# Attention queries and gates stored by token residue mod 4, and the d=1 band on the vector engine

**Profiler page.** One profiled execution on the slowest core, in us unless ns is written; L12 is line 12 of the kernel. 1 busy time (PEld: TensorE's weight loads), 2 busy tenths in 40 slices (PEclk: granted clock), 3 DMA queues, 4 the chain that ended last, 5 costly groups with the idle time before them and its releaser, 6 DMA issues.

```text
span 1006.3 us, 20364 instructions; the slowest of 8 cores (996.2 to 1006.3 us)
## 1 busy us (share of the span) xinstructions
PE 888.1 (88%) x5792; PEld 470.6 (47%) x5792; DVE 567.8 (56%) x816; ACT 612.0 (61%) x966; POOL 493.5 (49%) x606
## 2 busy tenths in 40 slices
PE   1599999999999999899998888787999989699996
PEld 1144445444454454454543445454656656444342
DVE  4157375565554754765625415777577466556666
ACT  3156457466565574565555558778788888634443
POOL 4114445356146254453451658778798898500000
PEclk9799999999999999999998989879999999999999
DMA  7994524215125034141123444665776360269997
GB/s 158 169 199 114 152 65 127 83 54 158 43 70 155 29 90 127 43 162 46 59 85 97 132 129 95 156 165 146 161 210 164 105 172 23 77 227 317 306 306 284
DMA packets 126442, 137.32 MB, mean 136 GB/s; under 512 B 67072, under 2 KB 108544, under 8 KB 125824
## 3 DMA queue, kind: packets, MB, share of 16 engines
q1 hardware_dynamic: 106240, 107.45, 35.9%
q0 software_dynamic: 10112, 12.58, 8.1%
q10 hardware_dynamic: 9984, 15.99, 5.7%
HBM read 104.28 MB, written 42.21 MB: 146 GB/s over the span
## 4 chain that ended last, share of the span: by engine, by line
PE 61%; issue 9%; DVE 9%; DMA 9%; ACT 9%; ACTq 1%; POOL 1%; SPq 0%; DVEq 0%; POOLq 0%
PE pp L458 28%; PE pO L1374 10%; PE psc L1350 8%; PE pp L456 5%; ACT P L1404 4%; DMA zt<-x 3%; DVE CUM L879 2%; DMA yhl<-yh_scr 2%; PE pc L1577 2%; PE pc L1579 2%; DMA W_F<-w_in 1%; PE ptr L468 1%; DVE zt L1609 1%; DVE Mt L887 1%; DMA xt<-x 1%
## 5 line engine op out<-in xcount | busy, mean ns | idle before, releaser
L1404 ACT ACTIVATE P<-psc 128x1024 bf16<-128x1024 f32 (+2 forms) x128 | 115.0, 956 | 30.2 <-PE psc L1350 29.5
L1350 PE MATMUL psc<-qTb,kTb 64*128 64x128 bf16 (+1 forms) x936 | 109.5, 363 | 15.5 <-ACT P L1404 10.0
L1034 POOL TENSOR_TENSOR qdec<-QS,E 128x512 bf16<-128x512 f32 x32 | 42.2, 1320 | 154.1 <-ACT E L701 120.8
L1374 PE MATMUL pO<-P,V 128*128 128x128 bf16 (+1 forms) x752 | 102.8, 307 | 12.5 <-POOL P L1514 9.9
L1512 POOL TENSOR_SCALAR_AFFINE_SELECT P<-P 128x512 bf16<-128x512 bf16 x128 | 89.1, 699 | 28.5 <-ACT P L1404 28.4
L1026 POOL TENSOR_SCALAR stB<-stS,gt 128x128 bf16<-128x128 f32 x96 | 56.3, 602 | 79.8 <-DVE stS L933 79.7
L1374 PEld LDWEIGHTS pO<-P,V 128*128 128x128 bf16 x752 | 76.2, 127 | 38.2 <-issue 35.6
L1452 DVE TENSOR_TENSOR accF<-pO,acc 128x1024 f32<-128x1024 f32 x32 | 39.2, 1225 | 76.2 <-PE pO L1374 76.2
L1042 POOL TENSOR_TENSOR yh<-Y,SG 128x512 bf16<-128x512 f32 x32 | 50.2, 1599 | 61.7 <-ACT SG L634 61.7
L871 DVE CAST Vt<-pp 128x512 bf16<-128x512 f32 x32 | 21.3, 686 | 103.9 <-PE pp L456 103.7
L1350 PEld LDWEIGHTS psc<-qTb,kTb 64*128 64x128 bf16 x936 | 50.9, 124 | 55.9 <-issue 37.9
(11 more groups left out here) (150 smaller groups left out, 1842.4 us busy)
## 6 DMA issues: line engine op xcount, KB each, us to landing
zt<-x SPq DMA_DIRECT2D x32, 512.0 KB, 8.3
out<-zt SPq DMA_DIRECT2D x32, 512.0 KB, 5.3
xt<-x ACTq DMA_DIRECT2D x24, 512.0 KB, 5.5
V<-v_scr SPq DMA_DIRECT2D x14, 768.0 KB, 7.0
v_scr<-vst SPq DMA_DIRECT2D x32, 192.0 KB, 1.9
qk_scr<-qst SPq DMA_DIRECT2D x32, 128.0 KB, 1.8
qk_scr<-kst SPq DMA_DIRECT2D x32, 128.0 KB, 1.8
yh_scr<-yh SPq DMA_DIRECT2D x32, 128.0 KB, 4.6
```

Source lines behind the costliest of these rows:

```text
L1350: ins = e.matmul(out=t[:, hh, col:col + w], lhsT=kTb[s % 2][hp, ks], rhs=qTb[s % 2][hp, qs], start=True, stop=True)
L1374: ins = e.matmul(out=pO[G % 2][:, hh, oc], lhsT=vb[:, hh * 64:hh * 64 + 128], rhs=prob(gp)[:, hh, col:col + w], start=g in opens and n_ == ...
L1404: e.activation(out=cols_of(prob(g)[:], g), in_=cols_of(psc[ring_of_unit[g] % 2][:], g), func=AF.Exp, scale=0.125).then_inc(s_exp, 1)
```

**Old kernel.**

| | before |
|---|---|
| time, median of 3 (lowest, highest) | 1006.98 us (1005.15, 1007.5) |
| profiled execution: its own time, its span | 1008.11 us, 1006.3 us |
| span of the eight cores | 996.2 to 1006.3 us |
| TensorE, VectorE, ScalarE, GpSimd busy | 88%, 56%, 61%, 49% of the span |
| chain of waits, share by engine | TensorE 61%, issue 9%, VectorE 9%, DMA 9%, ScalarE 9%, GpSimd 1% |
| 128x512 band cuts on GpSimd (L1512, L1514) | 128 and 112 of them, mean 699 and 681 ns |
| VectorE, `pO` to `acc` (L1446); `pO` + `acc` (L1452) | 32 and 32 of them, mean 1892 and 1225 ns |

**Reference program.**

```python
hn = rmsnorm(x, mix_norm_w)
aq, ak, av, ag, hq, hf, hi, hg = split(hn @ w_in, 8)      # eight times 512 columns
aq, ak = partial_rotary(aq, positions), partial_rotary(ak, positions)   # 16 of 64 dims
# 8 heads of 64; three patterns: query t attends t, t-d, ..., t-w
for (w, d) in ((128, 1), (512, 4), (2048, 16)):
    o_d, m_d, l_d = band_attention(aq, ak, av, w, d)
attn = sum(exp(m_d - m) * o_d) / sum(exp(m_d - m) * l_d)
rec  = hgrn2_chunked(silu(hq), 1 - f, hi, log f)          # gated linear recurrence
mixed = concat(head_rmsnorm(attn) * silu(ag), head_rmsnorm(rec) * silu(hg))
out = rmsnorm(x + mixed @ w_out, final_norm_w)
```

**Patch.** Queries and attention gates of a supertile are stored in the order t mod 4, t div 4: the projections of `aq` and `ag` read the activations with a stride of four elements and write PSUM in one piece. The d=4 queries are then in one piece, the d=16 queries have a stride of 4 (before: 16), and the d=1 queries come in four runs of 32. Values of d=4 write `pO` in one piece, those of d=1 in four runs of 32 for each block. The rotary tables get a second copy in the new order. The band of d1 and p1 units is cut by a product with a 0/1 tile on VectorE instead of an `affine_select` on GpSimd. The third stage reads `yhl` with a stride of 4 as weights, and takes rows of x and of the output with a stride of 4.

```diff
--- before.py
+++ after.py
@@ -59,7 +59,9 @@
     k = np.arange(128)[:, None]
     q = np.arange(128)[None, :]
     c[:, C_TRI:C_TRI + 128] = (k <= q).astype(np.float32)
-    am = np.concatenate([(q <= k), (q >= k)], axis=1).astype(np.float32)
+
+    t = 4 * (q % 32) + q // 32
+    am = np.concatenate([(t >= k), (t <= k)], axis=1).astype(np.float32)
     c[:, C_AMASK:C_AMASK + 256] = am
     rst = np.ones(512, np.float32)
     rst[0::64] = 0.0
@@ -72,7 +74,7 @@
     NT = S // 128
     nc = bass.Bass("TRN2", target_bir_lowering=False)
     x_d = nc.dram_tensor("x", [S, D], F32, kind="ExternalInput").ap()
-    pos_d = nc.dram_tensor("pos", [128, S // 16], I32, kind="ExternalInput").ap()
+    pos_d = nc.dram_tensor("pos", [128, S // 8], I32, kind="ExternalInput").ap()
     win_d = nc.dram_tensor("w_in", [D, 4096], F32, kind="ExternalInput").ap()
     wout_d = nc.dram_tensor("w_out", [D, D], F32, kind="ExternalInput").ap()
     cst_d = nc.dram_tensor("cst", [128, NCST], F32, kind="ExternalInput").ap()
@@ -85,8 +87,11 @@
     yh_d = nc.dram_tensor("yh_scr", [4, 128, S], BF16, kind="Internal").ap()
     cs_t = nc.dram_tensor("cs_scr", [2, 8, S], F32, kind="Internal")
     cs_d = cs_t.ap()
+    csr_t = nc.dram_tensor("csr_scr", [2, 8, S], F32, kind="Internal")
+    csr_d = csr_t.ap()
     x_v = x_d.rearrange("(n j p) d -> n p j d", j=4, p=128)
-    out_v = out_d.rearrange("(n j p) d -> n p j d", j=4, p=128)
+    xr_v = x_d.rearrange("(n p j) d -> n p j d", j=4, p=128)
+    out_v = out_d.rearrange("(n p j) d -> n p j d", j=4, p=128)
     win_v = win_d.rearrange("(dc p) c -> p dc c", p=128)
     wout_v = wout_d.rearrange("(mc p) c -> p mc c", p=128)
     yh_v = yh_d.rearrange("h p t -> p h t")
@@ -173,9 +178,9 @@
         pkv = ps("pkv", [128, 4, 128], F32)
         po = [ps(f"po{i}", [128, 512], F32) for i in range(2)]
 
-        tp = [Y1[n // 2][:, (n % 2) * 256:(n % 2) * 256 + 256] for n in range(7)]
-        tpi = Y1[0].bitcast(I32)[:, 0:256]
-        cosc, sinc = LNR[0][:, 0:256], LNR[1][:, 0:256]
+        tp = [Y1[0][:], Y1[1][:], Y1[2][:], Y1[3][:], E2[0][:], E2[1][:], E1[1][:, 0:256]]
+        tpi = Y1[0].bitcast(I32)[:]
+        cosc, sinc = LNR[0], LNR[1]
         ph.close()
 
 
@@ -193,6 +198,8 @@
 
         stretch_tiles(0)
         V16 = sb("V16", [128, 16, 2, 192], BF16)
+        AM = sb("AM", [128, 256], F32)
+        msk1 = sb("msk1", [128, 2, 4, 128], BF16)
         wsum = sb("wsum", [128, 2, 64], BF16)
         Pa = [sb(f"Pa{i}", [128, 2, 512], BF16) for i in range(5)]
         Pp4 = sb("Pp4", [128, 2, 512], BF16)
@@ -305,7 +312,10 @@
         s_V1 = [sem(f"V1_{i}") for i in range(2)]
         s_sc = sem("sc")
         s_exp = sem("exp")
+        s_mskD = sem("mskD")
         s_mskP = sem("mskP")
+        s_AM = sem("AM")
+        s_msk1 = sem("msk1")
         s_pv = sem("pv")
         s_ev = sem("ev")
         s_sgl = [sem(f"sgl{i}") for i in range(2)]
@@ -370,15 +380,17 @@
 
             for k, t in enumerate((cosc, sinc)):
                 e.wait_ge(s_sin, k + 1)
-                e.dma_start(out=cs_d[k].rearrange("f (g i) -> g f i", g=16), in_=t).then_inc(s_cso, 16)
+                e.dma_start(out=cs_d[k].rearrange("f (g i) -> g f i", g=16), in_=t[:, 0:256]).then_inc(s_cso, 16)
+                e.dma_start(out=csr_d[k].rearrange("f (g i) -> g f i", g=16), in_=t[:, 256:512]).then_inc(s_cso, 16)
 
             def load_tables(st):
                 if st:
                     e.wait_ge(s_RO, 2 * st)
                 else:
-                    e.wait_ge(s_cso, 32)
-                for k, t in enumerate((COS, SIN)):
-                    e.dma_start(out=t, in_=bass.AP(cs_t, k * 8 * S + st * 512, [[0, 16], [S, 8], [1, 512]])).then_inc(s_cs, 16)
+                    e.wait_ge(s_cso, 64)
+                for k in range(2):
+                    for rows, of in ((slice(0, 64), csr_t), (slice(64, 128), cs_t)):
+                        e.dma_start(out=CS[rows, k, :], in_=bass.AP(of, k * 8 * S + st * 512, [[0, 8], [S, 8], [1, 512]])).then_inc(s_cs, 16)
 
             def rotated_out(st):
                 tsl = slice(st * 512, (st + 1) * 512)
@@ -454,6 +466,8 @@
                 for dc in range(8):
                     if k in ("V", "av"):
                         ins = e.matmul(out=pp[b][:], lhsT=act[:, dc, u * 128:(u + 1) * 128], rhs=W[k][:, dc, :], start=(dc == 0), stop=(dc == 7))
+                    elif k in ("aq", "ag"):
+                        ins = e.matmul(out=pp[b][:].rearrange("p (r m) -> p r m", r=4), lhsT=W[k][:, dc, u * 128:(u + 1) * 128], rhs=act[:, dc, :].rearrange("p (m r) -> p r m", r=4), start=(dc == 0), stop=(dc == 7))
                     else:
                         ins = e.matmul(out=pp[b][:], lhsT=W[k][:, dc, u * 128:(u + 1) * 128], rhs=act[:, dc, :], start=(dc == 0), stop=(dc == 7))
                 ins.then_inc(s_pj, 1)
@@ -679,6 +693,7 @@
 
             def first_values():
                 e.wait_ge(s_pj, gidx(NST - 1, "ak", 3) + 1)
+                e.dma_start(out=AM[:], in_=cst_d[:, C_AMASK:C_AMASK + 256]).then_inc(s_AM, 16)
                 load_v16(e, 0)
                 load_v1(e, 0)
 
@@ -743,8 +758,8 @@
             e.activation(out=lnA[:], in_=lbA[:], func=AF.Ln).then_inc(s_lnA, 1)
             x_evict(0, 3)
             e.wait_ge(s_tab, 9)
-            e.activation(out=cosc, in_=tp[5], func=AF.Sin, scale=-1.0, bias=CST[:, C_HPI:C_HPI + 1]).then_inc(s_sin, 1)
-            e.activation(out=sinc, in_=tp[4], func=AF.Sin).then_inc(s_sin, 1)
+            e.activation(out=cosc[:], in_=tp[5], func=AF.Sin, scale=-1.0, bias=CST[:, C_HPI:C_HPI + 1]).then_inc(s_sin, 1)
+            e.activation(out=sinc[:], in_=tp[4], func=AF.Sin).then_inc(s_sin, 1)
             e.wait_ge(s_lb, 2)
             for st in range(NST):
                 more = st + 1 < NST
@@ -1044,7 +1059,7 @@
             def rotate(st):
                 n = 4 * st
                 e.wait_ge(s_RT, 32 * (st + 1))
-                e.wait_ge(s_cs, 32 * (st + 1))
+                e.wait_ge(s_cs, 64 * (st + 1))
                 if st:
                     e.wait_ge(s_RO, 2 * st)
                     e.wait_ge(s_roo, 32 * st)
@@ -1120,9 +1135,25 @@
             s0 = r + d * 128 * j
             return slice(s0, s0 + d * 127 + 1, d)
 
+
         def queries(b, d, r, j, nb):
-            s0 = r + d * 128 * j - b * HB
-            return slice(s0, s0 + d * (128 * nb - 1) + 1, d)
+            if d == 16:
+                first, dims = 2048 * j + 128 * (r % 4) + r // 4, [[512, 4], [4, 32]]
+            elif d == 4:
+                first, dims = 512 * j + 128 * r, [[512, nb], [1, 128]]
+            else:
+                first, dims = 512 * (j // 4) + 32 * (j % 4), [[32 if j % 4 < 3 else 416, nb], [128, 4], [1, 32]]
+            return first - b * HB, [x for x in dims if x[1] > 1]
+
+        def query_ap(t, half, first, dims):
+            return bass.AP(t, half * HB + first, [[HB, 64]] + dims)
+
+        def like(flat, dims):
+            if len(dims) == 1:
+                return flat
+            if len(dims) == 2:
+                return flat.rearrange("p (a b) -> p a b", a=dims[0][1])
+            return flat.rearrange("p (a b c) -> p a b c", a=dims[0][1], b=dims[1][1])
 
         def score_blocks(g):
             s, kind, n, k = units[g]
@@ -1179,7 +1210,7 @@
             elif kind == "d4":
                 for i in range(2):
                     r = 2 * k + i
-                    o = slice(r, 512, 4)
+                    o = slice(128 * r, 128 * r + 128)
                     if n % 4:
                         res.append((at[s, "d4", n - 1, k], i * 256 + 128, 128, o, 4, (r, n - 1 - 3 * b)))
                     elif b:
@@ -1209,7 +1240,7 @@
             return units[g][1] not in ("p4", "p1")
 
         opens, closes, pv_after, last_use, msk_of = set(), set(), {}, {}, {}
-        n_pv = n_p = 0
+        n_pv = n_d = n_p = 0
         seen = {}
         for g in range(NU):
             if has_values(g):
@@ -1220,8 +1251,12 @@
                 for piece in pieces(g):
                     last_use[piece[0]] = n_pv
             pv_after[g] = n_pv
-            n_p += 1
-            msk_of[g] = (s_mskP, n_p)
+            if units[g][1] in ("d1", "p1"):
+                n_d += 1
+                msk_of[g] = (s_mskD, n_d)
+            else:
+                n_p += 1
+                msk_of[g] = (s_mskP, n_p)
         closes = set(seen.values())
         prob_prev, seen = {}, {}
         for g in range(NU):
@@ -1347,7 +1382,7 @@
                 for ks, qs, col, w in score_blocks(g):
                     for hh in range(2):
                         hp = slice(hh * 64, (hh + 1) * 64)
-                        ins = e.matmul(out=t[:, hh, col:col + w], lhsT=kTb[s % 2][hp, ks], rhs=qTb[s % 2][hp, qs], start=True, stop=True)
+                        ins = e.matmul(out=like(t[:, hh, col:col + w], qs[1]), lhsT=kTb[s % 2][hp, ks], rhs=query_ap(qTb[s % 2], hh * 64, *qs), start=True, stop=True)
                 ins.then_inc(s_sc, 1)
 
             def values(g):
```

(49 more changed lines are left out.)

**Estimate beforehand.** TensorE was taken to bound the first stage, ScalarE the second after the change. 1007 - 27 (second stage) + 14 (first-stage reads) - 4 (fewer GpSimd waits) gave 990 us, range 965 to 1035.

**Outcome.** New time over old: 1.0757, so slower.

The changed kernel takes 1083.79 us (median), against 1007.24 us for the kernel before in the same session: ratio 1.0757, 95% interval 1.0727 to 1.0787. It is 77 us slower, where 17 us faster was forecast.

A forecast was written before the change was run, and what follows sets the result against it.

The forecast's parts named there:

- if a pair shares one stream of reads: First stage, aq and ag matmuls: a lone stride-4 read costs about 0.24 us per 512 columns against 0.21, about 14 us more.
- The rival named in the prediction: First stage: each half reads alone, 512 matmuls take some 0.25 us longer each, time near 1110 us; slower had chance 0.25.
- The second stage: Strides taken out of score and value matmuls: second stage at about 252 us, 27 less, with ScalarE as the bound.
- fewer waits on GpSimd: GpSimd loses about 80 us of cuts; 4 us less in the sum for fewer waits on it.
- the 200 forecast: Second stage: TensorE's busy time falls from 244 to about 200 us.
- ScalarE's 230 us: Second stage: ScalarE's 230 us of work stay untouched, so it becomes the bound.
- The copy into `acc`: VectorE's copy into acc gets cheaper; no size given.
- VectorE, which the forecast kept below ScalarE: Second stage: products add to VectorE's 174 us, yet it stays below ScalarE; a product can queue behind an addition and norm.
- The product on VectorE: VectorE gains some 64 products of 0.6 to 1.2 us each, estimated from its other 1024-column work.
- Tables, DMA, third stage: Tables, DMA and the third stage together cost 3 us at most.

**Why the prediction was wrong.**

**The main cause.** The kernel became 77 us slower because the 512 projection matmuls of aq and ag read their activations with a stride of 4 elements (8 bytes), and such a read takes 0.451 us per 512 columns instead of 0.216. That lengthened the first stage by 92 us, against 16 won in the second. With contiguous reads put back and all else changed, the kernel took 994.1 us, 1.15% less than before; with the strided reads alone put into the kernel before it took 1096.0 us, 9% more.

**The step that failed.** The prediction had the right evidence, d4 score matmuls that took 0.9 ns a column at a stride of 4, and read it through an assumption: such matmuls run as pairs on two halves of the rows, and if a pair shares one stream of reads, a lone matmul pays half of it. That priced the first stage at 14 us more. The chip showed that halves don't share: a lone matmul over 128 rows takes 0.451 us / 512 = 0.88 ns a column, as one of a pair did. The rival named in the prediction (each half reads on its own) was what happened; it was given too small a chance, and the rows of before spoke against the sharing. Eight contiguous score matmuls of 256 columns took 0.61 us there, one alone 0.27, so one pair followed another after (0.61 - 0.27) / 3 = 0.11 us. That is 0.44 ns a column for each half, as much as a lone matmul takes (0.42), so each half was already read at the full rate. The Trainium skill, "SBUF — State Buffer", the note on cachelines under "Door 1: The DMA port swizzle", has lines of 16 bytes and says that two hits on a line are enough for full bandwidth. By that rule a stride of 8 bytes would be free and the change a gain. The traces agree with the line of 16 bytes (the time doubled from a stride of 8 bytes to one of 16, 0.451 to 0.90 us, and stayed at 0.92 for 32) and disagree with the two hits: at a stride of 8 bytes there are two hits, and the reads took 2.1 times as long.

**The rival's size.** 1110 us was named for the bad case, 26 us above what came. The price of 120 us on TensorE was sized rightly (0.25 us a matmul named, 0.235 measured), but about 30 us of it came back. In one supertile of the changed kernel that was read closely, 2.4 us of TensorE's waits for the recurrence were filled, and against the later supertiles of the kernel before another 1.8 to 2 us came back, where the granted clock was 1.00 instead of 0.98. The first stage grew by 92 us; with contiguous reads put back it was 88 us shorter again.

**The second stage.** Forecast: 27 us less, and 4 more for fewer waits on GpSimd. Measured: 15.9 less (286.5 to 270.6). The prices per matmul were right: d4 values 1.92 to 1.05 us for sixteen, d=16 scores 2.12 to 1.39. TensorE fell from 244.8 to 205.5 us busy, near the 200 forecast. What was mis-sized is the step from there to the end: the stage was expected to come near ScalarE's 230 us and stopped at 41 above it. The forecast of 252 counted from a stage that ended 8 us too early (279 instead of 286.5 us), so in the cut used here it asked for about 30 above. ScalarE waited nearly as long for d4 and d1 scores as before (27.3 us against 30.2), TensorE waited 26 us for exp to free a score tile (before: 12), and the granted clock was 0.85 against 0.91. The copy into `acc` did not become cheaper, as was forecast, but dearer (2007 ns against 1892). The chain of waits of the second stage, by line, first before and then after:

```profile
by line: PE pO L1374 34.2%; PE psc L1350 27.9%; ACT P L1404 12.6%; issue 10.8%; DVE accF L1452 2.6%; PE pO L1384 1.9%; ACT Pa L1404 1.6%; ACT Pp L1404 1.1%; ACT SQA L1413 1.0%; DVE acc L1446 0.9%; POOL P L1512 0.9%; ACT LNRb L1419 0.8%; POO
...
by line: issue 20.2%; PE pO L1411 16.9%; PE psc L1385 15.9%; DVE acc L1500 9.6%; ACT P L1441 9.4%; ACT Pa L1441 9.3%; DVE Y1b L1518 4.4%; DVE P L1490 3.6%; DVE accF L1507 2.2%; ACT LNRb L1456 1.7%; ACT SQA L1450 1.3%; PE pO L1421 1.2%; PE p
```

TensorE's matmuls for scores and values fell from 62% of it to 33%, and VectorE's copy, norm, product and addition came to hold 20%, some 54 us, where 3.5% are seen before. So VectorE, which the forecast kept below ScalarE by its busy time (222 against 229 us, as measured), still entered the path. The clock explains little of it: with contiguous reads put back in the projections, the granted clock of the second stage was 0.90, and the stage still took 268.0 us. Which of the rest holds it at 270 us was not isolated.

**GpSimd.** Four us were forecast for its fewer waits; with the d1 band put back on it the second stage was 282.6 us instead of 270.6 and the kernel 1100.2 instead of 1083.8. So without the move of the band the strides taken out of TensorE gave 4 us (286.5 to 282.6). That run had two burdens more than the kernel before: its cuts cost GpSimd some 12 us more, and VectorE's norm steps took 1170 ns instead of 887. That the band's move gave the other 12 us is therefore shown for this order of queries only. The product on VectorE cost 747 ns for 1024 columns, inside the 0.6 to 1.2 us estimated.

**Tables, DMA, third stage.** 3 us at most were allowed; the start grew by 2 us (3 in the run with contiguous reads) and the third stage by 1.

**What to carry to other kernels.**

Price a change of layout where it is produced as well as where it is used: here 512 long matmuls in a stage that TensorE fills paid for shorter ones in a stage where three engines shared the load. When the trace has the same access at another shape, take its price per column as it stands, and ask for evidence before halving it. And when one engine gets much lighter in a stage with several nearly full ones, look for the next one on the chain of waits and not by busy time: TensorE's busy time fell by 39 us and the stage by 16, while VectorE came to hold a fifth of the chain.

**What the runs showed of the hardware.**

Reads of the moving bf16 operand by TensorE, 128 rows, 512 columns, time between two matmuls. The granted clock was 1.00 up to stride 4; at strides 8 and 16 it was 0.50 for most of the row, and the time was the same at both levels:

| stride, elements (bytes) | us per 512 columns | 16-byte pieces touched | ns per piece |
|---|---|---|---|
| 1 (2) | 0.216 | 64 | |
| four contiguous runs, swapped | 0.216 | 64 | |
| 2 (4) | 0.226 | 128 | 1.77 |
| 4 (8) | 0.451 | 256 | 1.76 |
| 8 (16) | 0.90 | 512 | 1.76 |
| 16 (32) | 0.92 | 512 | 1.79 |

The numbers are worked out as above; that of the runs is from sixteen matmuls in 3.62 us, that of stride 2 from sixteen in 3.78. One rate fits all strides: about 1.76 ns for each 16-byte piece of a partition. Contiguous, with eight columns to a piece, it is hidden behind the 0.42 ns a column that the matmul takes; with four columns to a piece the two are nearly equal (0.44 ns), and with fewer the pieces set the time. The piece is a reading of these six numbers; its size was not tested with another type.

Writes to PSUM: sixteen value matmuls of 128 columns took 1.92 us into every fourth f32 column and 1.05 us contiguous. The granted clock of a supertile was 0.98 with waits and a drop to the lower level, 1.00 with stride-4 matmuls that filled the waits. That is no rule for slow matmuls: at a stride of 8 elements the clock fell to 0.50 with TensorE busy throughout, and the kernel's mean was about 0.80 instead of 0.95.
